# Loading each 1 MB weight slot of the last stage as two DMAs of 4096 bytes per partition, on eight cores

**Trace summary.** One profiled execution on the slowest core, in us unless ns is written; L12 is line 12 of the kernel. 1 busy time (PEld: TensorE's weight loads), 2 busy tenths in 40 slices (PEclk: granted clock), 3 DMA queues, 4 the chain that ended last, 5 costly groups with the idle time before them and its releaser, 6 DMA issues.

```text
span 702.8 us, 11427 instructions; the slowest of 8 cores (689.8 to 702.8 us)
## 1 busy us (share of the span) xinstructions
PE 665.3 (95%) x4504; PEld 627.8 (89%) x4504; DVE 503.7 (72%) x714; ACT 393.7 (56%) x608; POOL 102.6 (15%) x104
## 2 busy tenths in 40 slices
PE   2999979999999999999999999999998998999785
PEld 2999969999999999999999999999997876887664
DVE  3867896766765766676576667657678899986685
ACT  4645654463555455455545545554566876866563
POOL 1210140014004101500410150041011100000000
PEclk9999998999999999999999999999999999999999
DMA  8922323003401400230141033013479899999993
GB/s 239 315 82 71 90 55 96 32 6 87 150 1 45 137 31 3 88 121 2 41 140 32 1 88 123 1 41 111 146 228 313 266 268 304 292 286 305 270 307 98
DMA packets 25781, 93.38 MB, mean 133 GB/s; under 512 B 4720, under 2 KB 9840, under 8 KB 20224
## 3 DMA queue, kind: packets, MB, share of 16 engines
q1 hardware_dynamic: 25728, 92.65, 43.9%
HBM read 87.85 MB, written 0.52 MB: 126 GB/s over the span
## 4 chain that ended last, share of the span: by engine, by line
PE 69%; issue 21%; DVE 4%; DMA 3%; ACT 1%; SPq 0%; POOL 0%; POOLq 0%; ACTq 0%
PE banks L547 9%; PE banks L546 9%; PE banks L548 8%; PE banks L526 8%; PE banks L525 8%; PE banks L527 8%; PE banks L604 3%; PE banks L627 2%; PE banks L585 2%; PE banks L586 2%; DMA x_rows<-in_norm_mix_g 1%; DMA w_raw<-in_w_units 1%; DVE w_lo L981 1%; PE banks L471 1%; DVE k_stack L999 1%
## 5 line engine op out<-in xcount | busy, mean ns | idle before, releaser
L546 PE MATMUL banks<-w_lo,hn_hi 128*128 128x256 f32 (+1 forms) x520 | 147.0, 283 | 0.5 <-DVE w_lo L981 0.5
L547 PE MATMUL banks<-w_hi,hn_lo 128*128 128x256 f32 (+1 forms) x520 | 146.4, 282 | 0.0
L548 PE MATMUL banks<-w_hi,hn_hi 128*128 128x256 f32 (+1 forms) x520 | 146.4, 281 | 0.0
L525 PE MATMUL banks<-hn_hi,w_lo 128*128 128x344 f32 (+1 forms) x384 | 125.4, 327 | 0.0
L526 PE MATMUL banks<-hn_lo,w_hi 128*128 128x344 f32 (+1 forms) x384 | 124.0, 323 | 0.0
L527 PE MATMUL banks<-hn_hi,w_hi 128*128 128x344 f32 (+1 forms) x384 | 123.6, 322 | 0.0
L546 PEld LDWEIGHTS banks<-w_lo,hn_hi 128*128 128x128 f32 (+1 forms) x520 | 97.1, 187 | 1.2 <-issue 0.9
L548 PEld LDWEIGHTS banks<-w_hi,hn_hi 128*128 128x128 f32 (+1 forms) x520 | 97.4, 187 | 0.3
L547 PEld LDWEIGHTS banks<-w_hi,hn_lo 128*128 128x128 f32 (+1 forms) x520 | 97.1, 187 | 0.2
L981 DVE TENSOR_TENSOR w_lo<-w_raw,w_hi 128x1024 fp32r<-128x1024 f32 x58 | 72.6, 1254 | 10.9 <-ACT w_hi L680 10.5
L525 PEld LDWEIGHTS banks<-hn_hi,w_lo 128*128 128x128 f32 x384 | 72.8, 190 | 0.0
(11 more groups left out here) (222 smaller groups left out, 1445.3 us busy)
## 6 DMA issues: line engine op xcount, KB each, us to landing
hn_raw<-in_w_rows SPq DMA_DIRECT2D x31, 1024.0 KB, 11.2
w_raw<-in_w_units SPq DMA_DIRECT2D x58, 512.0 KB, 5.4
f_raw<-in_w_rows SPq DMA_DIRECT2D x10, 1024.0 KB, 9.9
att<-in_x SPq DMA_DIRECT2D x6, 512.0 KB, 11.9
rope<-rope SPq DMA_DIRECT2D x64, 43.0 KB, 1.9
first_raw<-in_w_rows SPq DMA_DIRECT2D x2, 1024.0 KB, 7.8
rope<-in_w_units SPq DMA_DIRECT2D x3, 512.0 KB, 6.2
mask<-in_w_units SPq DMA_DIRECT2D x3, 512.0 KB, 5.8
```

Source lines behind the costliest of these rows:

```text
L525: pe.matmul(out, lo(slot, k, P), x_hi, start=(k == 0), stop=False)
L546: pe.matmul(out, x_hi, lo(slot, k % 4, 2 * P), start=(k == 0), stop=False)
L547: pe.matmul(out, x_lo, hi(slot, k % 4, 2 * P), start=False, stop=False)
L548: mm = pe.matmul(out, x_hi, hi(slot, k % 4, 2 * P), start=False, stop=(k == KT - 1))
```

**Old kernel.**

- time, median of 3 (lowest to highest): 702.5 us (698.98 to 709.57)
- the profiled execution: time, span of its slowest core: 704.67 us, 702.8 us
- spans of the eight cores: 689.8 to 702.8 us
- PE, DVE, ACT, POOL busy, share of the span: 95%, 72%, 56%, 15%
- DMA packets, moved: 25781, 93.38 MB

**Reference program.**

```python
ua = oa @ w_out_a[layer]                     # 1024 x 1024
ub = ob @ w_out_b[layer]                     # 1024 x 1024
merged = jax.nn.sigmoid(ga) * ua + jax.nn.sigmoid(gb) * ub
h = h + merged @ w_out[layer]                # 1024 x 1024
hm = rmsnorm(h, norm_mlp_g[layer])
h = h + jnp.square(jax.nn.relu(hm @ w_up[layer])) @ w_down[layer]   # 1024 x 4096, 4096 x 1024
h = rmsnorm(h, norm_final_g)
```

**Change tried.** A new method issues a slot's load as two DMAs, each of 8 of the 16 blocks of 128 columns, both to the same semaphore; who waits for the slot waits for 32 in place of 16. Both places that issue whole slots use it. The last slot, loaded in two halves already, stays as it is.

```diff
     def loaded(self, n):
-        return self.sem(n), 16 if n < 2 else 16 * ((n - 2) // RAW2 + 1)
+        return self.sem(n), 32 if n < 2 else 32 * ((n - 2) // RAW2 + 1)
+
+    def load(self, sp, n, a):
+
+        for part in range(2):
+            k = slice(8 * part, 8 * part + 8)
+            sp.dma_start(self.place(n)[:, k, :], self.weights(n, a)[:, k, :]).then_inc(self.sem(n), 16)
@@ stage_attend, SyncE
             if n >= 2:
                 sp.wait_ge(v_done, KEY_TILES * (UNITS - 1) + n)
-            sp.dma_start(rows.place(n), rows.weights(n, a)).then_inc(rows.sem(n), 16)
+            rows.load(sp, n, a)
```

**After the run.** Change in run time: +3.5%.

The changed kernel takes 726.91 us in the median (724.07 us at the lowest) against 702.36 us: 1.0353 times the kernel before, 95% interval 1.0292 to 1.0414. It is slower by 24.6 us. The medians in this document take in runs such as the one of 780.76 us here, in which four cores of one die show a granted clock of 0.84 to 0.88, and the ratios leave them out.

What follows compares the result with a forecast made beforehand. The weight stream's rate was taken to bound the last stage, with TensorE nearly level. From 702.5 us, 1 to 3 us came off for perhaps 2% more rate, the added issues costing nothing: 701 us, range 693 to 709 us.

Steps and rivals of the forecast that it cites:

- Where the stage is bound: Last stage: weight stream and TensorE nearly level, transfers set the pace from 600 to 680 us at 290 to 301 GB/s.
- Twice the packets: Slot loads: the change adds 43 DMA issues and twice the packets, taken as 4096 bytes each; the bytes stay.
- Packets of 4096 bytes move as fast: Weight stream: kernel-start loads of 4096 bytes per partition moved 309 to 334 GB/s, so no loss, perhaps 2% more rate.
- A second issue fits inside: SyncE's queue: an issue of 3524 ns is mostly waiting for room, so a second of some 0.5 us costs nothing.
- Half-row passes lose rate: Last stage's loads, 8192-byte stride, eight cores reading: 10% less rate, 124 us becomes 138, kernel about 716 us; slower by over 2%: 0.06.

**Why the prediction was wrong.**

The forecast was 701 us, no change; the kernel took 726.91 us, 1.0353 times the time before. The main cause is that the weight stream of the last stage lost 16% of its rate, from 301 to 253 GB/s (mean of the eight cores, 580 to 620 us), in a stage where the transfers set the pace. It has two parts. Reads of 512 bytes in 31 of the 43 slots, put in alone with one DMA per slot, brought 713.4 us, ratio 1.0164. The rest, 1.3 to 1.9% of the time before, came with splitting each slot into two DMAs on top of them (1.0294 with the halves packed in DRAM, 1.0353 as the change has them); what in the splitting costs it stays open.

- **Where the stage is bound: right.** The prediction said that the transfers set the pace toward the end of the kernel, so that only their rate counts. In the kernel after, ScalarE's waits for weights into `f_hi` went from 14.8 to 27.6 us, TensorE's idle time from 520 us on from 17.9 to 33.9 us, and the span grew by 21.8 us. The prediction took the 36.7 MB of the last stage's loads to need 124 us; with 253 for 301 GB/s that grows by 124 x (301/253 - 1) = 23.5 us, beside 24.6 us measured. With one DMA and 512-byte reads (270 GB/s) the same sum gives 14.2 us beside 11.0 us, so it is good to a few us.
- **"Twice the packets", of 4096 bytes: wrong, and this is the step that failed first.** The prediction took each half load to be read in pieces of 4096 bytes, and so expected no loss of rate. The packets went from 25781 to 87525. Into `hn_raw` a slot is written in pieces of 512 bytes, and the builder gives the source one run of 8192 bytes per partition for the whole slot only; for the half slot it cuts the source into 512 bytes too. It was to be seen before: the last slot was loaded in two halves already, and the page of the kernel before counted 5120 packets of 512 B to 2 KB, 2048 of which are the two halves of that slot.
- **"Packets of 4096 bytes move as fast": right, but the change makes such packets in 12 slots only.** With one DMA per slot and reads of 4096 bytes the kernel took 702.5 us, ratio 1.0003 (0.9986 to 1.0019).
- **What a 512-byte read costs.** In the packet records a packet of 8192 bytes took 428 ns, 26.8 ns per 512 bytes; one of 512 bytes took 30.7 ns, 3.9 ns or 15% more. With the DMA engines full in both, the rate of the stream (12 of its 43 slots still have long reads) fell from 301 to 270 GB/s. The Trainium skill, DMA: Bandwidth & Descriptors, section Why small descriptors are slow (HBM only), gives a fixed overhead of about 3 cycles per packet on the bus inside the DMA engine; at the 850 MHz that the same page gives for the fabric that is an estimate of 3.5 ns, and the 3.9 ns of this trace agree with it. They do not single it out: in the same stream the 8192-byte packets of the other slots also took longer, 467 ns for 428 ns. The Trainium skill, DMA: Bandwidth & Descriptors, section Specifications, puts the shortest transfer for line rate at 512 B; here 512-byte reads lost 10% of the rate, and the measurement decides.
- **"A second issue fits inside": right for SyncE, wrong for the stream.** The prediction took the second issue of a slot, some 0.5 us, to fit into the time that SyncE waits for room in its queue. SyncE's issues went from one of 3524 ns to two of 1774 ns, so its own time was free. But the prediction put nothing down for what a second DMA does to the stream: with 12 of the 43 slots split and no short reads the kernel took 707.27 us (1.0066), and with a second DMA of 192 bytes behind each whole 1 MB load 707.95 us (1.0062). With the whole change the DMA engines are busy for 0.94 of the time where short reads alone leave them at 1.00, and a 512-byte packet takes 31.7 ns for 30.7 ns. The Trainium skill, DMA: Bandwidth & Descriptors, section Rules for kernel authors, asks for 128 partitions and at least 1 MiB per DMA for the most bandwidth; these runs agree with it, at 1.3 to 1.9% of the time for halves of 512 KB on top of short reads.
- **"Half-row passes lose rate": a loss of rate came, but not from this.** The prediction's way to a slower end, at a chance of 0.06 for slower by over 2%, was 10% of the rate lost, 716 us, to reading half of each row at a time. That it named a slower end near to what came is luck. With each half packed as one contiguous block the kernel still took 723.36 us (1.0294, 1.0253 to 1.0336). If the layout has a part, the two ratios put it at 0.6%, and their intervals overlap.

What stays open is why splitting costs more than one more DMA (0.6%), and why four DMAs per slot (726.31 us, 1.0342) cost hardly more than two packed halves (1.0294). One account is that less is queued behind each load. The 16 DMA engines do not finish a load together (before, the 16 steps of a load's completion came over 1.4 us in the median), and with less behind it some of them would run dry sooner. Counted from the end of its issue, a load of 1 MB landed after 7.5 us, at 301 GB/s an estimated 2.3 MB on the way; a half landed after 6.6 us at 253 GB/s, 1.7 MB, and the busy share was lower, 0.94 for 0.99. But a packed quarter landed after 5.1 us at 249 GB/s, 1.3 MB, and the share was 0.97, which does not fit. No run here changes the amount queued by itself, so this is argued and not shown.

**What to carry to other kernels.**

Before costing a smaller DMA, work out the pieces that it is really read and written in: the page's packet counts and the access patterns of the built program show it, and a transfer of half the size can have 16 times shorter reads. Where a stage streams at the limit of its DMA engines, reads of 512 bytes took 15% longer per byte than reads of 8192, reads of 4096 cost the kernel nothing, and splitting each load in two on top of the short reads cost another 1.3 to 1.9% of the time. A split load should bring something that waits for its first half; here nothing did.

**What was not expected of the hardware.**

- A DMA of 16 x 12 bytes behind each 1 MB load cost 0.62% of the kernel, which is 4.4 us or 0.10 us per slot.
- What holds SyncE in an issue is not the number of DMAs in the queue, nor the bytes alone. With the tiny DMAs in, one issued behind a load into `f_raw` (whole rows of 8192 bytes as destination) took 0.43 us, and one issued behind a load of the same 1 MB into `hn_raw` (pieces of 512 bytes as destination) 2.83 us at 603.84 us. That the queue's room is counted in pieces would fit; no run tests it.
- The slower stream went with a lower clock: in the slowest core's last stage TensorE was granted 1.2 GHz for two stretches of 3.4 us (from 663.3 and 704.3 us), and the same matmuls took 4.0 us more; its idle time took 16.0 us more. Before the first stretch TensorE had been busy for 15.34 and 16.61 us of two windows of 20 us, before the second for 15.49 of 23 us. That the idle time brought the clock down is likely and not shown: the kernel before had 15.63 of 20 us from 660 to 680 us and kept the full clock until 699.7 us.
